# One more recurrence level in a block's first slot, and its closing products before the last slot's projection

## The chip, the cores and the metric

The kernel runs on one core of a Trainium2 chip. The metric is the device time of one execution in microseconds; a kernel's time is the median of its runs. The core has five engines with an instruction stream each: TensorE (matrix products, PE in the rows), VectorE (DVE), ScalarE (ACT), GpSimd (POOL) and SyncE (SP, which issues DMAs here). They are kept in step by semaphores alone.

## What is computed

The reference is an encoder layer over two sequences (512 and 1024 rows of 1024, taken as 1536 tokens here): a root mean square norm, a mixer, a second norm, and a feed-forward part of 16 experts which choose their tokens. The mixer multiplies the normed rows by an input matrix and gives half of the width to a Fourier transform, the other half to a gated linear recurrence of 4 heads, run forward and backward. The change touches the recurrence alone:

```
def chunked_gated_recurrence(q, k, v, logf):
    ...
        scores = jnp.einsum("bhtd,bhsd,bhtsd->bhts", qb, kb, decay)
        o = (jnp.einsum("bhts,bhsv->bhtv", scores, vb)
             + jnp.einsum("bhtd,bhdv->bhtv", qb * jnp.exp(b), state))
    ...
o = o_fwd + o_bwd
```

## The kernel before, in words

`encoder` (line 2055) runs three stages one after the other: `heads_phase` (input norm, projections, recurrence), `transform_and_output_phase` (Fourier transform, output projection, router) and `experts_phase`. Only `heads_phase` (line 255) is concerned.

It works through 12 blocks n of 512 tokens (4 heads times 3 blocks). A block has five projections (V, G, Q, ZF, ZB), each of eight contraction tiles with three products per tile (`three_products`, lines 62 to 66), and is projected in ten halves of 12 matrix products, the events "begin" and "proj". The scores between the tokens of a chunk of 128 are built level by level: level 0 is a token with itself (keys `k_sum`, line 832), level s joins neighbouring groups of 2^(s-1) tokens. For each level from 1 on, TensorE multiplies gathered keys with queries (line 846); VectorE waits for that product and then multiplies the decays into keys and queries (lines 710 to 716); ScalarE gathers the next keys into the single tile `keys` (`gather_keys`, line 510, copy in 519), and TensorE's next level waits for them (`keys_ready`, line 828). Levels 0 to 5 are gathered in the tile `near` (ScalarE in line 578, VectorE in 720), levels 6 and 7 go to `scores` directly, where ScalarE also copies `near` at level 6 (lines 588, 591, 596) and VectorE writes in 724. Behind the levels, "intra" (line 857) multiplies the scores with the values, "kt" (865) turns the keys of the two directions, ScalarE copies them (602), and "u" (872) makes each chunk's addition to the state of the recurrence, copied by ScalarE in 607. "update" (734 to 739, VectorE) and "inter" (879) carry the state from chunk to chunk; "square", "ss", "rstd", "bc" (897) and "out" (761) are the norm of the head's output. "vt" (820) turns the V projection of a block two ahead of the one whose levels run, and ScalarE copies it to `v_tok` (571).

All engines follow one list, `timeline`, built in lines 338 to 369: each takes from it the events in which it has a part, in the order of the list. A block n has 8 slots (line 360). Before, slot s holds level s, in slot 0 also "u" of block n-1, then what `at_slot` has for it, "gates" (VectorE's work on finished projections), then the next one or two halves of the stream of projections (`FILL`, line 337) and `at_end`, the norm's last events. Behind slot 7 come "intra" and "kt" of the block. `take_halves` (line 322) takes a "vt" that stands next in the stream along with the halves in front of it:

```
            while stream and (count or stream[0][0] == "vt"):
```

The stream is three halves ahead when block 0 begins (`LEAD`), so that the half of slot 7 is the begin of a G projection, which has "vt" right behind it. The norm's events lie in the slots of blocks with n % 3 = 1 (one block's output: "ss" in slot 4, "bc" at the end of slot 5) and n % 3 = 0, n > 0 (two blocks' outputs: squares in slot 5, "ss" in slot 6, "bc" and "out" at the end of slot 7).

Products go to five PSUM banks: projections to the ring `PJ` (banks 0 and 1), levels and the second of "kt" and "u" in turn to the ring `SC` (2 and 3), "vt", the first of "kt" and "u", "ss", and "bc" to bank `MS` (4), "bc" 2 excepted, which goes to `SC`. TensorE waits before it writes a bank until its last content was read (line 799). At a block's end ScalarE does: the copy of "vt", the copies of "kt", the near copy of level 0 (waiting for that product), the keys copy for level 1 (`gather_keys(n, 0)`, waiting for VectorE's `kq_made`), the copies of "u". Weights come by SP's DMAs, are cast by ScalarE (line 92) a block or more ahead and completed by GpSimd (96).

Of the kernel before, what the change touches and what calls it, by code (L numbers as in the profile page):

```python
# [27 lines left out]
LEVELS = 7  # L28
# [226 lines left out]
def heads_phase(nc, x_dram, norm_mix, weights, lb_params, out_norm, identity, masks, hT_hi, hT_lo, y_dram, u_dram, fourier, y_stored):  # L255
# [11 lines left out]
    with ExitStack() as ctx:  # L267
# [46 lines left out]
        NN = HEADS * NB  # L314
# [7 lines left out]
        def take_halves(count):  # L322
            taken = []
            while stream and (count or stream[0][0] == "vt"):
                count -= stream[0][0] != "vt"
                taken.append(stream.pop(0))
                if taken[-1][0] == "proj":
                    to_gate.append(("gates",) + taken[-1][1:])
            return taken

        def take_gates():
            taken = to_gate[:]
            del to_gate[:]
            return taken

        LEAD = 3
        FILL, LAST_FILL = (1, 1, 1, 1, 1, 2, 2, 1), (2, 2, 2, 1, 1, 1, 1, 1)
        timeline = []
        for j in range(NJ):
            timeline += take_halves(2) + take_gates()  # L340
        timeline += take_halves(LEAD)
        for n in range(NN + 1):
            at_slot, at_end = ([[] for _ in range(8)] for _ in range(2))
            if n >= 1 and n % NB != 2:
                h = (n - 1) // NB
                blocks = [0] if n % NB == 1 else [1, 2]
                chunks = [(b, c) for b in blocks for c in range(CH)]
                steps = len(chunks) - 1
                turns = [chunks, chunks[::-1]]
                for i in range(0, steps, 2):  # L350
                    pair = range(i, min(i + 2, steps))
                    s = 1 + i // 2
                    at_slot[s] += [("update", h, d, k, turns[d][k]) for k in pair for d in range(2)]
                    at_slot[s + 1] += [("inter", h, d, k, turns[d][k + 1]) for k in pair for d in range(2)]
                f = 2 + (steps - 1) // 2
                at_slot[f] += [("square", h, b) for b in blocks]
                at_slot[f + 1] += [("ss", h, blocks[0])]
                at_slot[f + 2] += [("rstd", h, blocks[0])]
                at_end[f + 2] += [(kind, h, b) for kind in ("bc", "out") for b in blocks]
            for s in range(8):  # L360
                if n < NN:
                    timeline.append(("level", n, s))
                if s == 0 and n >= 1:
                    timeline += [("u", n - 1, 0), ("u", n - 1, 1)]
                timeline += at_slot[s] + take_gates()
                timeline += take_halves(FILL[s] if n < NN else LAST_FILL[s]) + at_end[s]
            if n < NN:
                timeline += [("intra", n), ("kt", n, 0), ("kt", n, 1)]
        timeline += take_halves(len(stream)) + take_gates()


# [3 lines left out]
        for ev in timeline:  # L375
            if ev[0] == "proj" or ev[0] == "level":
                ring = PJ if ev[0] == "proj" and ev != ("proj", 0, ZF) else SC
                i = ring[turn[ring] % 2]
                turn[ring] += 1
            elif ev[0] in ("kt", "u") and ev[2] == 1 or ev[0] == "bc" and ev[2] == 2:  # L380
                i = SC[turn[SC] % 2]
                turn[SC] += 1
            elif ev[0] in ("vt", "kt", "u", "ss", "bc"):
                i = MS
            else:
                continue
            fill_of[ev] = (i, fills[i])
            free_at[ev] = reads[i]
            fills[i] += 1
            reads[i] += 2 if ev[0] == "level" and ev[2] == LEVELS else 1  # L390
            read_at[ev] = reads[i]
# [33 lines left out]
        def filled(eng, ev):  # L425
            i, m = fill_of[ev]
            eng.wait_ge(bank_filled[i], m + 1)
# [20 lines left out]
        with nc.Block(no_gpsimd_drain=True) as block:  # L448
# [45 lines left out]
            def _(act):  # L494
# [55 lines left out]
                for ev in timeline:  # L550
                    kind = ev[0]
                    if ev == ("proj", 0, V):
                        continue
                    if ev == ("proj", 0, G):
                        act.wait_ge(dve_step, 1)
                        nc.scalar.activation(lbw[:, 1], lbw[:, 0], ACT.Exp).then_inc(lb_exp, 1)
                        act.wait_ge(const_set, 2)
                    if kind == "proj":
                        _, n, j = ev
                        take_projection(ev)  # L560
                        if n % NB == NB - 1:
                            split_weights(n // NB + 1, j)
                    elif kind == "vt":
                        n = ev[1]
                        filled(act, ev)
                        act.sem_inc(sig_used[sig_of_v[n] % 2], 1)
                        if n >= NB:
                            filled(act, ("u", n - NB, 0))
                            filled(act, ("u", n - NB, 1))
                            act.wait_ge(intra_done, n - NB + 1)  # L570
                        nc.scalar.copy(v_tok[:, n % NB], bank[MS][:]).then_inc(bank_read[MS], 1)
                    elif kind == "level" and ev[2] == 0:
                        n = ev[1]
                        filled(act, ev)
                        i = fill_of[ev][0]
                        if n >= 1:
                            was_read(act, ("level", n - 1, NEAR))
                        nc.scalar.copy(near[:], near_view[i]).then_inc(bank_read[i], 1)
                        gather_keys(n, 0)
                    elif kind == "level" and ev[2] < LEVELS:  # L580
                        n = ev[1]
                        gather_keys(n, ev[2])
                        if ev[2] == NEAR + 1:
                            i = fill_of[ev][0]
                            act.wait_ge(intra_done, n)
                            was_read(act, ("level", n, NEAR))
                            for j, keys_of in enumerate(STRIPS):
                                nc.scalar.copy(scores[keys_of, :, keys_of], near[keys_of])
                            for j, keys_of in enumerate(STRIPS):
                                queries = STRIPS[j ^ 1]  # L590
                                copied = nc.scalar.copy(scores[keys_of, :, queries], bank[i][keys_of, :, queries])
                            copied.then_inc(bank_read[i], 1)
                    elif kind == "level":
                        filled(act, ev)
                        i = fill_of[ev][0]
                        nc.scalar.copy(scores[0:P // 2, :, P // 2:], bank[i][0:P // 2, :, P // 2:]).then_inc(bank_read[i], 1)
                    elif kind == "kt":
                        _, n, d = ev
                        filled(act, ev)
                        k_tok_unused(act, ev, d)  # L600
                        i = fill_of[ev][0]
                        nc.scalar.copy(k_tok[:, d], bank[i][:]).then_inc(bank_read[i], 1)
                    elif kind == "u":
                        _, n, d = ev
                        filled(act, ev)
                        i = fill_of[ev][0]
                        nc.scalar.copy(kq[n % NB][:, KF if d == 0 else KB].rearrange("p (c v) -> p c v", c=CH),
                                       bank[i][:]).then_inc(bank_read[i], 1)
                    elif kind == "square":
                        _, h, b = ev  # L610
                        for d in range(2):
                            act.wait_ge(inter_done[d], last_inter[(h, min(b, 1))][d])
                        k_tok_unused(act, ev, b // 2)
                        nc.scalar.activation(k_tok[:, b // 2], o_acc[b][:], ACT.Square).then_inc(squared, 1)
                    elif kind == "ss":
                        filled(act, ev)
                        i = fill_of[ev][0]
                        count = 1 + (ev[2] > 0)
                        nc.scalar.activation(rms[:, 0:count], bank[i][:, 0, 0:count * CH].rearrange("p (b c) -> p b c", c=CH),
                                             ACT.Sqrt, scale=1.0 / P, bias=eps[:]).then_inc(bank_read[i], 1)  # L620
# [1527 lines left out]
```

## Time and profile before

| | |
|---|---|
| median of 3 runs | 2583.38 us (2582.35 to 2585.03) |
| profiled execution, its own time | 2586.09 us |
| its span | 2584.3 us |
| TensorE busy, share of the span | 2527.5 us, 98% |
| VectorE busy | 1649.1 us, 64% |
| ScalarE busy | 1370.7 us, 53% |

The span runs from the first to the last instruction of the profiled execution, its own time has what lies around that as well. A busy TensorE is one with a product in its pipeline; where it waits for another engine, its row in the timeline carries that wait in brackets with the instruction that ended it. Times in rows are microseconds from the start of the span, durations of single instructions too where not marked as ns. A product in full fp32 counts as two instructions (so that the 16 of a level are 32). The heads stage has its levels between 66 and 529 us.

### The profile page before, as it was taken

The page shows a single profiled execution, that of the slowest core. Times are in us where ns is not written, and L with a number is a line of the kernel's source. Part 1 is how long each engine was busy: PE and PEld are TensorE (multiplying, and loading weights), DVE is VectorE, ACT ScalarE, POOL GpSimd, SP SyncE. Part 2 cuts the span into 40 slices and gives each one's busy share as a digit, 9 for nine tenths or more (in the row PEclk, how much of TensorE's full clock was granted, in tenths as well). Part 3 has the DMA queues.
Part 4 walks back from the last instruction along what each step waited for, and adds up shares of the span by engine and source line. Part 5 has one row for each costly group of instructions (what it writes and reads, how often), then busy time and mean ns, then how long its engine had stood idle before and what let it go on. Part 6 is the DMA issues. An engine that isn't in the chain of part 4 may idle for free.

```text
span 2584.3 us, 45433 instructions
## 1 busy us (share of the span) xinstructions
PE 2527.5 (98%) x18658; PEld 2286.5 (88%) x18658; DVE 1649.1 (64%) x1927; ACT 1370.7 (53%) x1559; POOL 264.7 (10%) x238
## 2 busy tenths in 40 slices
PE   7999999999996999999999999999999999999998
PEld 6787877788876999999999999999999999999997
DVE  6455555435377766767666676766767666676767
ACT  6434353424445555655556555555555556555556
POOL 3102020101101010110101001010010101101010
PEclk9999999999997999999999999999999999999999
DMA  4101010126327676766757667676776767667677
GB/s 157 30 18 55 2 54 2 57 98 227 133 105 288 238 251 224 259 237 231 263 215 263 225 254 252 227 252 230 249 251 228 252 227 253 238 239 255 223 257 277
DMA packets 62486, 503.73 MB, mean 195 GB/s; under 512 B 7568, under 2 KB 8080, under 8 KB 37808
## 3 DMA queue, kind: packets, MB, share of 16 engines
q1 hardware_dynamic: 46224, 448.88, 47.7%
q0 software_dynamic: 16160, 53.38, 6.9%
q8 instruction: 77, 1.26, 0.2%
q14 instruction: 25, 0.20, 0.0%
HBM read 465.07 MB, written 37.22 MB: 194 GB/s over the span
## 4 chain that ended last, share of the span: by engine, by line
PE 67%; DVE 1%; ACT 1%; issue 0%; DMA 0%; POOL 0%; DVEq 0%; POOLq 0%; ACTq 0%
PE up_banks_b L1982 15%; PE up_banks_a L1982 15%; PE up_banks_b L1985 6%; PE up_banks_a L1985 6%; PE up_banks_b L2002 2%; PE up_banks_b L2000 2%; PE up_banks_b L2001 2%; PE up_banks_b L1999 2%; PE up_banks_b L2003 2%; PE up_banks_a L2003 2%; PE up_banks_a L2000 2%; PE up_banks_a L2002 2%; PE up_banks_a L1999 2%; PE up_banks_a L2001 2%; PE up_banks_b L1980 1%; PE up_banks_a L1980 1%
## 5 line engine op out<-in xcount | busy, mean ns | idle before, releaser
L1805 DVE TENSOR_TENSOR big_lo<-ew_raw,big_hi 128x4096 fp32r<-128x4096 f32 x192 | 849.6, 4425 | 419.4 <-ACT big_hi L1645 419.2
L1645 ACT CAST big_hi<-ew_raw 128x4096 fp32r<-128x4096 f32 x192 | 697.4, 3632 | 506.8 <-PE up_banks_a L1982 224.2
L1982 PE MATMUL up_banks_b<-x_parts,big_hi 128*128 128x384 f32 x2048 | 582.9, 356 | 0.0
L1982 PE MATMUL up_banks_a<-x_parts,big_hi 128*128 128x384 f32 x2016 | 573.8, 356 | 0.0
L1985 PE MATMUL up_banks_b<-x_parts,big_lo 128*128 128x192 f32 x1792 | 449.0, 251 | 0.0
L1985 PE MATMUL up_banks_a<-x_parts,big_lo 128*128 128x192 f32 x1764 | 442.0, 251 | 0.0
L1982 PEld LDWEIGHTS up_banks_b<-x_parts,big_hi 128*128 128x128 f32 x2048 | 370.9, 189 | 0.0
L1982 PEld LDWEIGHTS up_banks_a<-x_parts,big_hi 128*128 128x128 f32 x2016 | 365.1, 189 | 0.6
L1985 PEld LDWEIGHTS up_banks_b<-x_parts,big_lo 128*128 128x128 f32 x1792 | 341.4, 191 | 0.0
L1985 PEld LDWEIGHTS up_banks_a<-x_parts,big_lo 128*128 128x128 f32 x1764 | 336.1, 191 | 0.6
L64 PE MATMUL bank<-big_hi,w_hi 128*128 128x512 f32 x576 | 236.8, 411 | 0.0
L66 PE MATMUL bank<-big_hi,w_lo 128*128 128x512 f32 x576 | 225.7, 392 | 0.0
L65 PE MATMUL bank<-big_lo,w_hi 128*128 128x512 f32 x576 | 225.2, 391 | 0.0
L713 DVE TENSOR_TENSOR kq<-kq,decay 128x512 f32<-128x512 f32 x84 | 58.0, 691 | 180.2 <-PE bank L846 180.2
L1631 POOL DMA_INDIRECT residual<-table,this_token x15 | 24.2, 1614 | 1428.3 <-DVE yp L1913 1428.3
L66 PEld LDWEIGHTS bank<-big_hi,w_lo 128*128 128x128 f32 x576 | 108.4, 188 | 24.2
L64 PEld LDWEIGHTS bank<-big_hi,w_hi 128*128 128x128 f32 x576 | 108.5, 188 | 22.4
L65 PEld LDWEIGHTS bank<-big_lo,w_hi 128*128 128x128 f32 x576 | 108.7, 189 | 19.2
L519 ACT COPY keys<-kq 128x512 f32<-128x512 f32 x84 | 55.7, 663 | 112.5 <-DVE kq L715 111.9
L96 POOL TENSOR_TENSOR w_lo<-w_raw,w_hi 128x512 fp32r<-128x512 f32 x48 | 73.1, 1537 | 410.4 <-ACT w_hi L92 410.1
L1666 ACT CAST h_parts<-ups 128x384 fp32r<-128x384 f32 x128 | 65.4, 511 | 78.4 <-DVE ups L1871 78.4
L1999 PE MATMUL up_banks_b<-big_hi,h_parts 128*128 128x512 f32 x256 | 101.0, 394 | 0.0
(308 smaller groups left out, 4092.5 us busy)
## 6 DMA issues: line engine op xcount, KB each, us to landing
ew_raw<-in_expert_weights SPq DMA_DIRECT2D x192, 2048.0 KB, 7.8
w_raw<-in_w_heads SPq DMA_DIRECT2D x48, 256.0 KB, 2.8
x_in<-in_x SPq DMA_DIRECT2D x12, 512.0 KB, 4.6
x_d<-in_x POOLq DMA_DIRECT2D x12, 512.0 KB, 4.0
residual<-x_d POOLq DMA_DIRECT2D x12, 512.0 KB, 2.9
ffn_in<-h_and_xT_d POOLq DMA_DIRECT2D x12, 512.0 KB, 2.9
ew_raw<-residual SPq DMA_DIRECT2D x12, 512.0 KB, 5.2
tab<-in_tables POOLq DMA_DIRECT2D x10, 512.0 KB, 7.3
```

What stands on the lines that cost most here:

```text
L64: nc.tensor.matmul(out, w_hi, x_hi, start=start, stop=False, skip_group_check=True)
L65: nc.tensor.matmul(out, w_hi, x_lo, start=False, stop=False, skip_group_check=True)
L66: return nc.tensor.matmul(out, w_lo, x_hi, start=False, stop=stop, skip_group_check=True)
L1645: nc.scalar.copy(w_hi[:, c % RING], raw[:, c % RAW]).then_inc(hi_done, 1)
L1805: nc.vector.tensor_tensor(w_lo[:, c % RING], raw[:, c % RAW], w_hi[:, c % RING].bitcast(F32), ALU.subtract).then_inc(lo_done, 1)
L1982: last = nc.tensor.matmul(out[:, 0:2 * CAP], hi, x[:, k], start=n == 0, stop=n == KT - 1, skip_group_check=True)
L1985: nc.tensor.matmul(out[:, ALL_HI], lo, x[:, k, ALL_HI], start=False, stop=False, skip_group_check=True)
L1999: nc.tensor.matmul(s_bank[i], h[:, t, S_HI], hi, start=a, stop=False)
L2000: nc.tensor.matmul(s_bank[i], h[:, t, H_S_LO], hi, start=False, stop=False)
L2001: nc.tensor.matmul(s_bank[i], h[:, t, S_HI], lo, start=False, stop=b)
L2002: nc.tensor.matmul(p_bank[i], h[:, t, H_P_BOTH], hi, start=a, stop=False)
L2003: last = nc.tensor.matmul(p_bank[i], h[:, t, H_P_BOTH], lo, start=False, stop=b)
```

## The change

Level 0 and level 1 stand in slot 0, level s+1 in slot s up to level 7 in slot 6. "intra" and both "kt" stand at the front of slot 7. "bc" of block 1 takes its bank from the ring `SC`, as that of block 2 does. ScalarE does the keys copy of level 0 ahead of the near copy.

```
+        LEVELS_AT = ((0, 1),) + tuple((level,) for level in range(2, LEVELS + 1)) + ((),)
...
             for s in range(8):
                 if n < NN:
-                    timeline.append(("level", n, s))
+                    timeline += [("level", n, level) for level in LEVELS_AT[s]]
                 if s == 0 and n >= 1:
                     timeline += [("u", n - 1, 0), ("u", n - 1, 1)]
+                if s == 7 and n < NN:
+                    timeline += [("intra", n), ("kt", n, 0), ("kt", n, 1)]
                 timeline += at_slot[s] + take_gates()
                 timeline += take_halves(FILL[s] if n < NN else LAST_FILL[s]) + at_end[s]
-            if n < NN:
-                timeline += [("intra", n), ("kt", n, 0), ("kt", n, 1)]
...
-            elif ev[0] in ("kt", "u") and ev[2] == 1 or ev[0] == "bc" and ev[2] == 2:
+            elif ev[0] in ("kt", "u") and ev[2] == 1 or ev[0] == "bc" and ev[2] >= 1:
                 i = SC[turn[SC] % 2]
...
                     elif kind == "level" and ev[2] == 0:
                         n = ev[1]
+                        gather_keys(n, 0)
                         filled(act, ev)
                         i = fill_of[ev][0]
                         if n >= 1:
                             was_read(act, ("level", n - 1, NEAR))
                         nc.scalar.copy(near[:], near_view[i]).then_inc(bank_read[i], 1)
-                        gather_keys(n, 0)
```

## Rows read from the trace of the kernel before

**Rows 1.** The page: busy time, share of the span and instructions of each engine.
```profile
PE 2527.5 (98%) x18658; PEld 2286.5 (88%) x18658; DVE 1649.1 (64%) x1927; ACT 1370.7 (53%) x1559; POOL 264.7 (10%) x238
```

**Rows 2.** Busy time of each engine in the heads stage: stretch, its length, busy (instructions), clock, DMA.
```profile
66.00:535.00 469.00, 465.13 (x5467) 374.06 (x5466) 243.50 (x516) 198.59 (x390) 57.20 (x44) 1.00 0.10 32
```

**Rows 3.** Waits of TensorE, 66 to 535: waited for, us in total, times, longest.
```profile
PE bank L897 <- ACT v_tok L571: 2.5, 3, 0.8
PE bank L846 <- ACT keys L519: 0.9, 3, 0.3
PE bank L872 <- ACT k_tok L602: 0.3, 1, 0.3
```

**Rows 4.** TensorE's timeline, end of block 4: start, us, what, [idle before <- releaser].
```profile
257.74 0.60 PE L820 MATMUL bank<-ident_b,sig 128*128 128x128 f32 x4
258.17 1.06 PE L857 MATMUL o_acc<-scores,v_tok 128*128 128x128 f32 x8
259.17 1.09 PE L865 MATMUL bank<-ident_b,kq 128*128 128x128 f32 x8
260.19 0.46 PE L846 MATMUL bank<-q,k_sum 128*32 128x32 f32 x32
260.60 2.04 PE L872 MATMUL bank<-v_tok,k_tok 128*128 128x128 f32 x16
...
265.31 0.54 PE L846 MATMUL bank<-kq,keys 128*32 128x32 f32 x32
```

**Rows 5.** ScalarE's timeline, start of block 0.
```profile
67.03 0.59 ACT L571 COPY v_tok<-bank 128x512 f32<-128x512 f32 x1 [2.60 <-PE bank L820]
67.51 0.27 ACT L578 COPY near<-bank 128x128 f32<-128x128 f32 x1
67.67 0.88 ACT L519 COPY keys<-kq 128x512 f32<-128x512 f32 x1
```

**Rows 6.** TensorE's timeline, start of block 0.
```profile
66.31 0.60 PE L820 MATMUL bank<-ident_b,sig 128*128 128x128 f32 x4
66.84 0.46 PE L846 MATMUL bank<-q,k_sum 128*32 128x32 f32 x32
```

**Rows 7.** ScalarE's timeline, block 4, slot 1: keys for level 2.
```profile
228.82 0.67 ACT L519 COPY keys<-kq 128x512 f32<-128x512 f32 x1
```

**Rows 8.** TensorE's timeline, block 4, slot 2: level 2.
```profile
229.64 0.46 PE L846 MATMUL bank<-kq,keys 128*32 128x32 f32 x32 [0.30 <-ACT keys L519]
```

**Rows 9.** TensorE's timeline, block 3, slot 6: level 6 and "ss".
```profile
205.47 0.46 PE L846 MATMUL bank<-kq,keys 128*32 128x32 f32 x32
205.74 0.76 PE L889 MATMUL bank<-ones,k_tok 128*32 128x1 f32 x64
```

**Rows 10.** ScalarE's timeline, end of block 4: the copy of "vt".
```profile
258.53 0.59 ACT L571 COPY v_tok<-bank 128x512 f32<-128x512 f32 x1 [3.00 <-PE bank L820]
```

**Rows 11.** TensorE's timeline, end of block 3: both "bc" and "intra".
```profile
216.98 2.05 PE L897 MATMUL bank<-ident_b,o_rstd 128*128 128x128 f32 x16 [0.84 <-ACT v_tok L571]
218.87 1.06 PE L857 MATMUL o_acc<-scores,v_tok 128*128 128x128 f32 x8
```

**Rows 12.** VectorE's timeline, end of block 3: both "out".
```profile
218.24 0.69 DVE L761 TENSOR_TENSOR gate<-gate,bank 128x512 f32<-128x512 f32 x1 [3.43 <-PE bank L897]
219.14 0.69 DVE L761 TENSOR_TENSOR gate<-gate,bank 128x512 f32<-128x512 f32 x1 [0.20 <-PE bank L897]
```

**Rows 13.** ScalarE's timeline, block 3, slots 5 and 6: squares, and copies into the scores.
```profile
201.35 1.08 ACT L614 ACTIVATE k_tok<-o_acc 128x512 f32<-128x512 f32 x2
...
207.85 1.21 ACT L588 COPY scores<-near 32x128 f32<-32x128 f32 x4
209.08 1.06 ACT L591 COPY scores<-bank 32x128 f32<-32x128 f32 x4
```

**Rows 14.** ScalarE's timeline, block 5, slot 2: keys for level 3.
```profile
270.60 0.62 ACT L519 COPY keys<-kq 128x512 f32<-128x512 f32 x1 [2.66 <-DVE kq L715]
```

**Rows 15.** TensorE's timeline, block 5, slot 3: level 3.
```profile
272.07 0.46 PE L846 MATMUL bank<-kq,keys 128*32 128x32 f32 x32
```

More of the change, by code:

```diff
@@ L337, in heads_phase @@
         FILL, LAST_FILL = (1, 1, 1, 1, 1, 2, 2, 1), (2, 2, 2, 1, 1, 1, 1, 1)
+        LEVELS_AT = ((0, 1),) + tuple((level,) for level in range(2, LEVELS + 1)) + ((),)
         timeline = []
@@ L361, in heads_phase @@
                 if n < NN:
-                    timeline.append(("level", n, s))
+                    timeline += [("level", n, level) for level in LEVELS_AT[s]]
                 if s == 0 and n >= 1:
                     timeline += [("u", n - 1, 0), ("u", n - 1, 1)]
+                if s == 7 and n < NN:
+                    timeline += [("intra", n), ("kt", n, 0), ("kt", n, 1)]
                 timeline += at_slot[s] + take_gates()
                 timeline += take_halves(FILL[s] if n < NN else LAST_FILL[s]) + at_end[s]
-            if n < NN:
-                timeline += [("intra", n), ("kt", n, 0), ("kt", n, 1)]
         timeline += take_halves(len(stream)) + take_gates()
@@ L379, in heads_phase @@
                 turn[ring] += 1
-            elif ev[0] in ("kt", "u") and ev[2] == 1 or ev[0] == "bc" and ev[2] == 2:
+            elif ev[0] in ("kt", "u") and ev[2] == 1 or ev[0] == "bc" and ev[2] >= 1:
                 i = SC[turn[SC] % 2]
@@ L573, in _ @@
                         n = ev[1]
+                        gather_keys(n, 0)
                         filled(act, ev)
@@ L578, in _ @@
                         nc.scalar.copy(near[:], near_view[i]).then_inc(bank_read[i], 1)
-                        gather_keys(n, 0)
                     elif kind == "level" and ev[2] < LEVELS:
```

## The prediction

> **What bounds the kernel now.** I read the page's busy shares first: TensorE is busy for 98% of the span [rows 1]. The change touches only the heads stage, so next came the busy times of that stretch: from 66 to 535 us TensorE is busy 465.13 of 469 us at a granted clock of 1.00, which is its higher level, 2.4 GHz; VectorE and ScalarE are busy about half [rows 2]. A faster helper engine is worth nothing there; what counts is only when TensorE waits. Its list of waits has three lines in this stretch: 2.5 us on the copy of the turned values (three times, at the "bc" product), 0.9 us on the copy of the keys (three times, at a level product), 0.3 us on the copy of turned keys (once) [rows 3]. Together that is 3.7 us, the most that a mere reordering can win. Then I read the timeline of TensorE around the end of a block, and ScalarE beside it.
>
> At the end of block 4 TensorE issues, without a wait, "vt" at 257.74, "intra" at 258.17, both "kt" at 259.17, level 0 at 260.19, both "u" from 260.60 for 2.04; then follows the next half projection, and level 1 at 265.31 [rows 4]. The reader is to see how much lies between "vt" and level 1: 7.57 us. In that time ScalarE copies the values, two turned keys, the near tile, and the keys that level 1 needs.
>
> **The parts.** (a) *Levels 0 and 1 in one slot, "intra" and "kt" moved ahead of slot 7's half.* ScalarE runs the events in the order of the timeline. The begin of slot 7 (half a G projection) is always followed by "vt", which comes along behind it. The order becomes "vt", level 0, level 1, "u". ScalarE does the copy of "vt" first and only then the keys copy of level 0, on which level 1's product waits. The edit that puts this copy ahead of the near copy gets it past the near copy (0.16 us, from 67.51 to 67.67 [rows 5]), not past the copy of the values. The keys' other conditions are early: the keys of the next block are made in slot 6 and 7, before the last half of slot 7.
>
> The trace has the new neighbours once, at the stage's start: "vt" at 66.31, level 0 at 66.84 [rows 6]; ScalarE's value copy at 67.03, its next instruction at 67.51, the keys copy of 0.88 us [rows 5]. From "vt", T: the value copy starts at T+0.72, what follows it 0.48 later, at T+1.20, the keys are done at T+2.08; from there to a level product it is 0.15 us, by a level that waited for keys: copy from 228.82 for 0.67 us, product at 229.64 [rows 7, 8]. So level 1 starts at T+2.23. TensorE is ready for it at T+0.53 plus one level of 0.27 (205.47 to 205.74 [rows 9]), at T+0.80. Wait: 1.43 us. At the end of block 4 the value copy starts at 258.53, 0.79 behind "vt" [rows 10], which makes the wait 1.50; and with "vt" taking 0.43 to its neighbour, as there [rows 4], TensorE is ready at T+0.70 and the wait is 1.60. I take 1.5, from the row of the same kind of block end, between the ends 1.4 and 1.6. It happens wherever "vt" is directly ahead of the levels: "vt" is copied 11 times in the stage behind the first, 3 of them have "bc" in between, so 8 times: **+12.0 us** (11.2 to 12.8).
>
> What is queued behind: level 0's and 1's products and "u" on TensorE, on ScalarE the near copy, then the wait for VectorE before the next keys, then the two "u" copies. Level 2 comes both "u" (2.04) and a half after level 1, and from one level to the next even the half alone is enough, part (f) below.
>
> (b) *The three block ends with "bc" (behind blocks 3, 6 and 9).* With "bc" 1 in a bank of the level ring, it no longer waits for the value copy: -0.84 each [rows 11]. But now levels 0 and 1 take exactly the two banks of the two "bc", and wait for VectorE's "out" products. Those end 1.95 and 2.85 us after the first "bc" starts (218.24 and 219.14, 0.69 each [rows 12]), plus 0.15: levels at +2.10 and +3.00. "bc" takes 1.89 (216.98 to 218.87), so without a wait they would start at +1.89 and +2.16. So 0.84 us comes back. Net 0 (from -0.84 if "out" comes in time to +0.3, if VectorE is late; three times: -2.5 to +0.9). The keys copy is hidden here by 1.89 us of "bc".
>
> (c) *The last block's wait on turned keys* (0.33) goes, as a half now lies between "kt" and "u": **-0.3 us**.
>
> (d) *The wait of 0.30 on keys, three times*, at level 2 of blocks 4, 7 and 10. It is ScalarE that is late there, with a table load, a sigmoid and two weight casts ahead of the keys copy; these stay at the front of slot 1, and now level 3 follows them in place of level 2. It stays. Level 1's strided product takes 0.54 where others take 0.46 [rows 4, 8], and no longer lies ahead of this wait: **+0.2 us**.
>
> (e) *The work itself.* No product is added or removed. The small products stand in as many groups between halves as before, 97. Only neighbours change: a level beside whole-tile products takes 0.41 (260.19 to 260.60 [rows 4]), beside small ones 0.27 [rows 9]. Level 0 gains this, level 1 gets it. Cost nothing, with 0.14 per block either way: -1.7 to +1.7 us.
>
> (f) *Levels 6 and 7 a slot earlier.* ScalarE's eight copies into the scores (1.21 and 1.06 us) now come in slot 5, ahead of the two squares of 1.08 in blocks 3, 6 and 9 [rows 13]. Squares then end some 6.2 us into slot 5, "ss" is issued at about 6.75: hidden by half a microsecond. From one level to the next with one half between, keys are done at 271.22 and used at 272.07 [rows 14, 15]: 0.85 us of slack, enough. SP's stores and GpSimd's weight parts are not moved past anything that waits; the weights are cast a block ahead. Nothing.
>
> Sum: 12.0 + 0 - 0.3 + 0.2 + 0 = +11.9 us. The heads stage ends behind TensorE, and what follows starts when it is over, so all of it counts. The profiled execution took 2586.09 us (span 2584.30), 2.7 above the median of the runs, 2583.38; I expect 2598.0 for its like and **2595.3** for the median.
>
> By the Trainium skill's page "ScalarE: Activation LUTs", section "What ACT_TABLE_LOAD costs", an instruction with immediate scale and bias takes 186 ns + 0.833 ns per element, an estimated 612 ns at 512 elements for any pattern. By this the wait would be a quarter of a microsecond shorter; the trace disagrees for the first keys copy (0.88) and agrees for the plain ones (0.59).
>
> **The rivals.** *The keys come in time.* If ScalarE's keys copy for the next block were done before level 1 needs it (T+0.80), part (a) would cost nothing, and the sum is -0.1 us, 2583.3; with "out" in time too and the good ends of (e), -2.5 - 1.7 - 0.3 + 0.2 = -4.3, 2579.1. This is the not-slower side: its place is the row of level 1, its point is whether the copy starts before T-0.2. For it speaks that the keys are made long before; against it the event order, in which "vt" cannot be overtaken, and its copy that starts at T+0.72. 9%.
>
> *The keys copy is as short as its later kin* (0.62 [rows 14]): 0.26 less, 8 times, 2.1 us less: 2593.2. Against it: 0.88 at its only place shown here. 5%.
>
> *Further waits behind the shifted queues.* The "ss" waits for squares behind the eight copies, level 2 for a late copy, level 1 for a VectorE held up by "out". If (f) costs 0.3 us in each of 12 blocks, +3.6: 2598.9. For it: ScalarE's queue in slot 5 is full for 6 us; against it: the slacks above. 14%.
>
> The forecast itself has 72%.
>
> **How the numbers follow.** Low end of the parts: 11.2 - 2.5 - 0.3 + 0.2 - 1.7 = +6.9, 2590.3. High: 12.8 + 0.9 + 0.2 + 1.7 = +15.6, 2599.0, and the further waits push to 2601. I give 2589.5 to 2601; the case in which the keys come in time is what lies outside. A measurement of this kernel can tell about 0.2%, 5.2 us, from no change. Slower than 2588.5: the forecast and the two slower rivals together 91%, of which 1% lies below 2588.5: 90%. Within: 7% (that 1% and two thirds of the first rival), faster: 3%, its last third.
>
> **What would show it.** In the profile after: TensorE's level products with a wait on the keys copy, 11 in all or more, eight of them near 1.4 us, at the first level with keys; on ScalarE the keys copy directly behind the value copy; the wait on the value copy gone; two waits on VectorE's gate product near 0.2 and 0.6 us at three block ends; the last 0.33 gone. If the eight waits are absent, step (a) is wrong, and if the stage's end (535) moves by much less than the total, the carry-over to the end is.

## The result, and the profile after

The changed kernel takes 2589.78 us (median of 16 runs, 2587.35 to 2591.24), the kernel before 2584.70 us (16 runs beside it). The ratio is 1.0019, 95% interval 1.0012 to 1.0025: 5.1 us slower. The forecast was 11.9 us slower, 2595.3 us, with a range that began at 2589.5. The sign and the eight main waits came as forecast; the work itself, put at nothing, came out 5.3 us cheaper, and the block ends with "bc" won 1.2 us where nothing was expected. That 2589.78 still lies inside the range, 0.3 us above its low end, is luck: the range was built on three runs of the kernel before with a median of 2583.38, and its 16 runs here have 2584.70. The change of 5.1 us lies below the +6.9 that the low ends of the parts add up to. Experiments led to a version of the same schedule at 2574.26 us, faster than both.

TensorE's waits in the heads stage after the change (waited for, us in total, times, longest):

```profile
PE bank L847 <- ACT keys L520: 11.4, 11, 1.4
PE bank L847 <- DVE gate L762: 1.3, 3, 0.4
```

Before, the keys cost 0.9 us in three waits [rows 3]. Now there are eleven, and the wait on the value copy is gone, as is the last one on turned keys. Three waits on VectorE's "out" are new. The profile counts such a wait from the modelled end of the instruction before it, which is later than the moment at which the next could have been issued; distances of starts are the fuller measure, and this document goes by them.

TensorE's timeline at the end of block 4, to be held against [rows 4] (start, us, what, idle before and releaser):

```profile
257.58 0.40 PE L66 MATMUL bank<-big_hi,w_lo 128*128 128x512 f32 x1
257.81 1.06 PE L858 MATMUL o_acc<-scores,v_tok 128*128 128x128 f32 x8
258.70 1.04 PE L866 MATMUL bank<-ident_b,kq 128*128 128x128 f32 x8
259.50 0.48 PE L64 MATMUL bank<-big_hi,w_hi 128*128 128x512 f32 x1
259.81 0.39 PE L65 MATMUL bank<-big_lo,w_hi 128*128 128x512 f32 x1
...
262.32 0.60 PE L821 MATMUL bank<-ident_b,sig 128*128 128x128 f32 x4
262.84 0.46 PE L847 MATMUL bank<-q,k_sum 128*32 128x32 f32 x32
264.58 0.54 PE L847 MATMUL bank<-kq,keys 128*32 128x32 f32 x32 [1.28 <-ACT keys L520]
265.05 2.05 PE L873 MATMUL bank<-v_tok,k_tok 128*128 128x128 f32 x16
266.86 0.48 PE L64 MATMUL bank<-big_hi,w_hi 128*128 128x512 f32 x1
```

ScalarE's timeline there:

```profile
263.11 0.59 ACT L572 COPY v_tok<-bank 128x512 f32<-128x512 f32 x1 [2.69 <-PE bank L821]
263.59 0.84 ACT L520 COPY keys<-kq 128x512 f32<-128x512 f32 x1
264.33 0.27 ACT L580 COPY near<-bank 128x128 f32<-128x128 f32 x1
```

The order is that of the forecast: value copy 0.79 after "vt", keys copy 0.48 later, done at 264.43, level 1 at 264.58. From level 0 to level 1 are 1.74 us where 0.27 would do. The excess over 0.27 at the eight places where "vt" stands directly ahead of the levels (the start of the stage and seven block ends without "bc") is 1.39, 1.39, 1.46, 1.59, 1.47, 1.59, 1.46 and 1.58, together 11.9 us.

Just as plain is what I had not forecast: "intra" and "kt" on their own, between two halves, take 259.50 - 257.81 = 1.69 us, where at the block's end they took 2.02 (258.17 to 260.19 [rows 4]). Below, a "group" is a run of such small products between two halves.

The end of block 3, TensorE and then VectorE, against [rows 11, 12]:

```profile
221.31 1.95 PE L898 MATMUL bank<-ident_b,o_rstd 128*128 128x128 f32 x16
223.22 0.46 PE L847 MATMUL bank<-q,k_sum 128*32 128x32 f32 x32
224.11 0.54 PE L847 MATMUL bank<-kq,keys 128*32 128x32 f32 x32 [0.43 <-DVE gate L762]
```

```profile
222.47 0.69 DVE L762 TENSOR_TENSOR gate<-gate,bank 128x512 f32<-128x512 f32 x1 [6.49 <-PE bank L898]
223.37 0.69 DVE L762 TENSOR_TENSOR gate<-gate,bank 128x512 f32<-128x512 f32 x1 [0.20 <-PE bank L898]
```

"bc" comes without a wait; level 1 starts 2.80 us after it, on the end of the second "out" (224.06), 0.62 late (0.89 behind level 0 where 0.27 would do).

As a measure of the stage I take the time from the first level 0 to the last "ss", from these rows, the first of the kernel before being in [rows 6] at 66.84. Before (its last "ss") and after:

```profile
563.74 0.71 PE L889 MATMUL bank<-ones,k_tok 128*32 128x1 f32 x64
```

```profile
66.35 0.46 PE L847 MATMUL bank<-q,k_sum 128*32 128x32 f32 x32
...
568.23 0.71 PE L890 MATMUL bank<-ones,k_tok 128*32 128x1 f32 x64
```

That is 496.90 us before and 501.88 us after, +4.98, about the whole difference. The granted clock stayed at 1.00 there in both, the 2.4 GHz level. How fine this measure is, the projections show: the 1346 steps from one projection product to the next that all but two of the kernels below have alike add up to between 307.5 and 308.3 us, so half a microsecond between two stages says little. The rest of the kernel varies more, and each stage length is from one execution; that of bc_bank_undone took 2589.62 us, the shortest of its five runs, which have a median of 2593.70. The same measure for the nine kernels below, with their medians:

| kernel | median, us | ratio to before (95%) | stage, us |
|---|---|---|---|
| before | 2584.70 | | 496.90 |
| after | 2589.78 | 1.0019 (1.0012 to 1.0025) | 501.88 |
| keys_first | 2579.82 | 0.9977 (0.9967 to 0.9987) | 490.96 |
| intra_at_end | 2584.07 | 0.9999 (0.9989 to 1.0008) | 496.20 |
| join_only | 2587.61 | 1.0011 (1.0001 to 1.0021) | 500.41 |
| vt_slot1 | 2576.96 | 0.9969 (0.9956 to 0.9981) | 489.45 |
| level0_apart | 2579.00 | 0.9981 (0.9971 to 0.9990) | 491.59 |
| near_first | 2593.65 | 1.0036 (1.0022 to 1.0050) | 507.30 |
| bc_bank_undone | 2593.70 | 1.0035 (1.0020 to 1.0049) | 505.17 |
| bc2_in_ms | 2574.26 | 0.9966 (0.9952 to 0.9980) | 487.96 |
| vt_moved_only | 2579.45 | 0.9980 (0.9970 to 0.9989) | 491.60 |

### The profile page after: what moved, and what is told of

Same layout as the page of the kernel before. It is cut to its first block, busy times and chain, and to the rows that moved or that the text cites. A ratio compares the mean times of both kernels' runs of the same rounds, so it can differ in the third digit from the quotient of the medians.

```text
span 2588.7 us, 45433 instructions
## 1 busy us (share of the span) xinstructions
PE 2524.1 (98%) x18658; PEld 2288.2 (88%) x18658; DVE 1647.8 (64%) x1927; ACT 1369.2 (53%) x1559; POOL 262.0 (10%) x238
## 4 chain that ended last, share of the span: by engine, by line
PE 67%; DVE 1%; ACT 1%; issue 0%; DMA 0%; POOL 0%; DVEq 0%; POOLq 0%; ACTq 0%
PE up_banks_b L1983 15%; PE up_banks_a L1983 15%; PE up_banks_a L1986 6%; PE up_banks_b L1986 6%; PE up_banks_b L2003 2%; PE up_banks_b L2001 2%; PE up_banks_b L2002 2%; PE up_banks_b L2000 2%; PE up_banks_a L2004 2%; PE up_banks_b L2004 2%; PE up_banks_a L2001 2%; PE up_banks_a L2003 2%; PE up_banks_a L2000 2%; PE up_banks_a L2002 2%; PE up_banks_b L1981 1%; PE up_banks_a L1981 1%
```

## The experiments

Two questions were open: what the eight waits are really worth, as the kernel lost only 5 us, and what had paid the difference.

**keys_first.** The keys copy is put ahead of the value copy in ScalarE's order.

```
                     elif kind == "vt":
                         n = ev[1]
+                        if n >= 1:
+                            gather_keys(n - 1, 0)
                         filled(act, ev)
...
                     elif kind == "level" and ev[2] == 0:
                         n = ev[1]
-                        gather_keys(n, 0)
+                        if n == NN - 1:
+                            gather_keys(n, 0)
```

> The changed kernel, but ScalarE copies the keys for level 1 of the next block ahead of the copy of the turned values. Theory W (each of the eight waits of level 1 costs TensorE 1.5 us, and nothing absorbs them): the eight waits go, but the first u product now waits about 0.25 us for the value copy, eight times: 12 - 2 = 10 us faster than the changed kernel, about 2579.8; heads stage (level 0 of block 0 to the last ss) about 492 instead of 501.9 us. Rival A (the waits are partly absorbed later, which is why the change cost only 5 us: 0.6 us each): about 5 us faster at most, 2585.

2579.82 us, 10.0 us below the changed kernel; the stage is 10.9 us shorter. With the 1.0 us of new waits at "u" that is the 11.9 us of the eight waits: they are worth their full 1.5 us each, and rival A falls. ScalarE's timeline at the end of block 4 shows the keys copied long before "vt" (257.21 here):

```profile
255.20 0.89 ACT L520 COPY keys<-kq 128x512 f32<-128x512 f32 x1
258.00 0.59 ACT L574 COPY v_tok<-bank 128x512 f32<-128x512 f32 x1 [1.91 <-PE bank L824]
258.49 0.27 ACT L583 COPY near<-bank 128x128 f32<-128x128 f32 x1
```

The wait of "u" on the value copy was smaller than I had put it: "u" starts 0.62 after level 1, against 0.47 to 0.49 without a wait, about 0.14 in place of 0.25, at seven block ends.

**vt_slot1.** "vt" leaves the block's end.

```
-            stream += proj(n, V) + [("begin", n, G), ("vt", n), ("proj", n, G)]
-            stream += [e for j in (Q, ZF, ZB) for e in proj(n, j)]
+            stream += proj(n, V) + proj(n, G) + [("begin", n, Q), ("vt", n), ("proj", n, Q)]
+            stream += [e for j in (ZF, ZB) for e in proj(n, j)]
```

> The changed kernel with vt put one slot later, behind the first half of the Q projection in slot 1, so that at the block's end neither TensorE nor ScalarE has it ahead of the levels. Theory W: the eight waits of 1.5 us go and nothing takes their place: 12 us faster than the changed kernel, about 2577.8, which is also below the kernel before; the three waits on VectorE's out products (0.6 us) stay. Rival A: about 5 us faster than the changed kernel, 2585, no different from before.

2576.96 us, 12.8 below the changed kernel, and 7.7 below the kernel before. TensorE's only waits left in the stage are those on "out":

```profile
PE bank L847 <- DVE gate L762: 1.3, 3, 0.4
```

The waits on keys in three blocks (0.3 in the list, nearly 0.4 by starts) went too: "vt" now stands ahead of that level, and TensorE works where it waited.

**intra_at_end.** keys_first, with "intra" and "kt" back at the block's end. This was to tell where the more than 5 us that the waits don't account for come from: from the number of groups of small products, or from which products are neighbours.

```
                 if s == 0 and n >= 1:
                     timeline += [("u", n - 1, 0), ("u", n - 1, 1)]
-                if s == 7 and n < NN:
-                    timeline += [("intra", n), ("kt", n, 0), ("kt", n, 1)]
                 timeline += at_slot[s] + take_gates()
                 timeline += take_halves(FILL[s] if n < NN else LAST_FILL[s]) + at_end[s]
+            if n < NN:
+                timeline += [("intra", n), ("kt", n, 0), ("kt", n, 1)]
```

> keys_first with intra and both kt put back behind the last half of slot 7, so that slot 7 has no small products of its own and each block has one group less between halves. Theory S (what costs is a seam between products of the 32-wide array tile and whole-tile ones, about 0.2 us a pair; whole-tile products between halves have no seam; before level 0 they do have one): intra and kt cost 2.0 us here against 1.7 on their own, +0.25 x 12 = 3 us, less the 8 x 0.25 of the value copy wait, which they cover: about 1 us slower than keys_first. Rival G (each group between halves costs 0.2 us, as part (e) of the prediction had it): 12 groups fewer, 2.4 us, and 2 us of cover: 4.4 us faster than keys_first.

Slower than keys_first by 4.3 us (stage 5.2). TensorE at the end of block 4:

```profile
256.91 0.60 PE L824 MATMUL bank<-ident_b,sig 128*128 128x128 f32 x4
257.35 1.06 PE L861 MATMUL o_acc<-scores,v_tok 128*128 128x128 f32 x8
258.34 1.09 PE L869 MATMUL bank<-ident_b,kq 128*128 128x128 f32 x8
259.36 0.46 PE L850 MATMUL bank<-q,k_sum 128*32 128x32 f32 x32
260.16 0.54 PE L850 MATMUL bank<-kq,keys 128*32 128x32 f32 x32 [0.34 <-ACT k_tok L606]
260.63 2.05 PE L876 MATMUL bank<-v_tok,k_tok 128*128 128x128 f32 x16
```

The reader sees a wait that neither theory had: the second "kt" holds one of the two banks of the levels' ring, and level 1, which needs it right behind level 0, waits for ScalarE's copy of it, 0.80 us from level to level instead of 0.27. Over the stage the distances from level 0 to level 1 have an excess of 6.8 us here (the last block, whose keys copy stands behind both copies of "kt", has 1.5 of it), 1.9 in keys_first; keys_first has 1.0 of waits of "u" that this one hasn't, and this one has again the last block's wait on turned keys, 0.5. Without waits the kernel is slower by 5.2 - 4.9 + 1.0 - 0.5 = 0.8 us, where seams foretold 3 and the rule of groups 2.4 faster. The rows say why it isn't faster: "intra" and "kt" take 2.01 us (257.35 to 259.36) in the group, 1.69 by themselves. Why it is so little slower, they say too: "vt" takes 0.44 to "intra" and 0.53 to level 0 in keys_first, and the first projection product behind a group takes 0.32 to the next in place of 0.23, also behind "kt" (259.50 to 259.81 above), which is 0.09 for each of the 12 groups that are gone. So rival G is out at 0.2 us a group, but a group of whole-tile products is not quite free; theory S has the sign but not the size.

**join_only.** The kernel before with level 1 behind level 0, nothing else (ScalarE's keys copy as in keys_first).

```
+        LEVELS_AT = ((0, 1), ()) + tuple((level,) for level in range(2, LEVELS + 1))
...
-                    timeline.append(("level", n, s))
+                    timeline += [("level", n, level) for level in LEVELS_AT[s]]
```

> The kernel before with one part of the change: level 1 in slot 0 behind level 0 (its keys copied ahead of the value copy); levels 2 to 7 stay in slots 2 to 7, slot 1 has no level, intra and kt stay at the block's end, the bank of bc is as before. Theory S: level 1 alone took 0.56 us between two halves, joined it adds 0.33: 12 x 0.23 = 2.8 us, and the wait for keys at level 2 of three blocks (0.37 each) goes, as nobody needs keys in slot 1: 3.9 us faster than before, stage 493.0 instead of 496.9 us. If joining is worth nothing and the gain is all in intra and kt: 1.1 us faster. The three waits on the value copy stay.

A miss: 2587.61, 3 us slower than before. Its waits:

```profile
PE bank L850 <- ACT k_tok L606: 3.4, 10, 0.3
PE bank L850 <- ACT keys L520: 3.0, 7, 1.3
PE bank L901 <- ACT v_tok L574: 2.5, 3, 0.8
PE bank L876 <- ACT k_tok L606: 0.3, 1, 0.3
```

The first line is the wait of intra_at_end; from level 0 to level 1 the excess is again 6.8 us by starts, of which the last block's 1.5 is a wait on keys. The waits on keys at level 2 of three blocks went, as expected, but levels 3 and 5 of the same blocks wait now, together 1 us more than level 2 did. Without what the two kinds of wait add (6.8 + 1.0) the stage would be about 4 us shorter than before, not 3.5 longer. So joining the levels pays only together with the move of "kt" to slot 7's front, which frees the bank in time. I had not seen that this move does this for the change.

**level0_apart.** vt_slot1 with the join undone in another way, so that no bank gets scarce: level 0 stands behind "kt" in slot 7.

```
-        LEVELS_AT = ((0, 1),) + tuple((level,) for level in range(2, LEVELS + 1)) + ((),)
+        LEVELS_AT = ((1,),) + tuple((level,) for level in range(2, LEVELS + 1)) + ((),)
...
         timeline += take_halves(LEAD)
+        timeline.append(("level", 0, 0))
...
                     timeline += [("intra", n), ("kt", n, 0), ("kt", n, 1)]
+                    timeline += [("level", n + 1, 0)] if n + 1 < NN else []
```

> vt_slot1 with level 0 of the next block taken out of slot 0 and put behind kt at the front of slot 7: as many groups between halves as before it (joining of levels 0 and 1 undone, nothing else). Theory S (seams between the 32-wide products and whole-tile ones): kt now has level 0 behind it (1.02 instead of 0.80), level 0 ends a group (0.39), and level 1 begins its group alone: 4.65 instead of 4.34 us per block for the two groups, 12 x 0.3 = 3.7 us slower than vt_slot1, about 2580.7. Theory G (only the number of groups counts): 0, 2577.0. No new wait for either.

2579.00, 2.0 slower than vt_slot1 by the medians, 2.1 by the stage. TensorE has no wait at all in this stage, and vt_slot1 has 3 x 0.62 = 1.9 us of waits on "out", which I had overlooked in the expectation; so the seams cost 2.1 + 1.9 = 4.0 us, against 3.7 expected and 0 by theory G. Of these 4.0, 3.1 lie in the groups, 0.4 in the projection products right behind them, and 0.5 in the other projection steps, which is within what these differ by from kernel to kernel. TensorE's rows at the end of block 4:

```profile
252.90 1.04 PE L868 MATMUL bank<-ident_b,kq 128*128 128x128 f32 x8
253.87 0.46 PE L849 MATMUL bank<-q,k_sum 128*32 128x32 f32 x32
254.26 0.53 PE L64 MATMUL bank<-big_hi,w_hi 128*128 128x512 f32 x1
```

and in vt_slot1:

```profile
252.91 1.04 PE L866 MATMUL bank<-ident_b,kq 128*128 128x128 f32 x8
253.71 0.48 PE L64 MATMUL bank<-big_hi,w_hi 128*128 128x512 f32 x1
...
256.61 0.46 PE L847 MATMUL bank<-q,k_sum 128*32 128x32 f32 x32
256.89 0.56 PE L847 MATMUL bank<-kq,keys 128*32 128x32 f32 x32
257.38 2.05 PE L873 MATMUL bank<-v_tok,k_tok 128*128 128x128 f32 x16
```

"kt" takes 0.80 before a whole-tile projection and 0.97 before a 32-wide level; a level takes 0.27 before another level, 0.39 before a projection.

**near_first.** The changed kernel with the order of its two ScalarE copies undone.

```
-                        gather_keys(n, 0)
                         filled(act, ev)
...
                         nc.scalar.copy(near[:], near_view[i]).then_inc(bank_read[i], 1)
+                        gather_keys(n, 0)
```

> The changed kernel with one edit undone: ScalarE copies the near tile ahead of the keys again. Theory W (ScalarE's queue behind vt sets when level 1 starts): at eight block ends the keys are 0.16 us later, +1.3; at the three with bc the near copy waits for level 0, which comes behind both bc, and the keys copy behind it: level 1 at 3.6 instead of 2.8 us after the first bc, +2.4. Together 3.7 us slower than the changed kernel, 2593.5. Rival: the order of the two copies is worth nothing, 2589.8.

2593.65 us, 3.9 slower than the changed kernel, the stage 5.4. At the end of block 3 level 1 starts at 224.98, 3.61 after the first "bc" (221.37), as expected; at the eight places with "vt" directly ahead 0.16 to 0.18 later. The rest is a block end that I hadn't counted, that of block 10, where no "vt" stands and the near copy alone delays the keys by 1.5 us:

```profile
508.11 0.54 PE L847 MATMUL bank<-kq,keys 128*32 128x32 f32 x32 [1.35 <-ACT keys L520]
```

**bc_bank_undone.** The changed kernel with the bank of "bc" as before.

```
-            elif ev[0] in ("kt", "u") and ev[2] == 1 or ev[0] == "bc" and ev[2] >= 1:
+            elif ev[0] in ("kt", "u") and ev[2] == 1 or ev[0] == "bc" and ev[2] == 2:
```

> The changed kernel with bc of block 1 back in bank MS. If the removed wait on the value copy is worth what starts show (bc started 1.0 us later than it could), and level 1 waits for the second out product either way: 3 x 1.0 = 3.0 us slower than the changed kernel, 2592.8. By part (b) of the prediction (what the bank wins, the wait on out gives back): no difference.

2593.70 us and 3.3 us more in the stage: the bank edit is worth 3 us in this kernel. The wait on "out" is the same with it and without (0.62 and 0.65 by starts), so it comes from putting level 1 behind level 0 and not from the bank, which part (b) of the prediction had tied together.

```profile
PE bank L898 <- ACT v_tok L572: 2.5, 3, 0.8
PE bank L847 <- DVE gate L762: 1.4, 3, 0.5
```

**vt_moved_only.** The kernel before with the "vt" edit of vt_slot1 alone.

> The kernel before with vt alone moved to slot 1 (as in vt_slot1), nothing of the change. Theory S + W: bc no longer waits for the value copy, 3 x 1.0 = 3 us faster than the kernel before, stage about 494 instead of 496.9 us; vt_slot1 stays 4.5 us ahead of this one, because it alone has the cheaper seams (5.5 us) less three waits on out (1.9 us) and plus the tail (0.3 us). Rival: all that vt_slot1 won lay in vt, so that this kernel is as fast as vt_slot1 (stage 489.5).

2579.45 us, 5.0 below the kernel before, 2 more than expected. The stage is 5.3 shorter: 3.0 from "bc", 1.1 from the three waits on keys (0.37 each by starts), which "vt" fills here too, and by difference 1.2 from seams of "vt", which stands no longer ahead of "intra": at the ends of blocks 1 and 4 "intra" takes 0.89 to 0.90 in place of 1.00, "kt" 0.96 to 0.97 in place of 1.02. vt_slot1 stays 2.5 us ahead of it (2.15 in the stage), not 4.5. Beyond the last wait on turned keys (0.3) nothing waits here:

```profile
PE bank L872 <- ACT k_tok L602: 0.3, 1, 0.3
```

By starts that last wait is 0.5 to 0.6 us ("kt" takes 1.37 to "u", 0.80 to a projection). So the change's own seams are worth 2.15 + 1.9 (its waits on "out") - 0.5, about 3.5 us, once "vt" is out of the way.

**bc2_in_ms.** vt_slot1 with the second "bc" in the bank that "vt" has left.

```
-            elif ev[0] in ("kt", "u") and ev[2] == 1 or ev[0] == "bc" and ev[2] >= 1:
+            elif ev[0] in ("kt", "u") and ev[2] == 1 or ev[0] == "bc" and ev[2] == 1:
```

> vt_slot1 with bc of block 2 in bank MS, which vt has left, and bc of block 1 in the ring of the levels. Level 0 and level 1 then need only the first out product: the three waits of 0.62 us on out go, the first u product waits about 0.3 us for the second out instead: 3 x 0.3 = 1 us faster than vt_slot1, about 2576.0, which only the trace can tell. Rival: the wait moves to u in full, no difference.

2574.26 us, 10 us below the kernel before. The stage is 1.5 us shorter than in vt_slot1, 1.0 expected; no wait of TensorE in it is left in the list of waits, and at the end of block 3 level 1 follows level 0 by 0.27:

```profile
216.19 0.46 PE L847 MATMUL bank<-q,k_sum 128*32 128x32 f32 x32
216.46 0.56 PE L847 MATMUL bank<-kq,keys 128*32 128x32 f32 x32
217.11 2.05 PE L873 MATMUL bank<-v_tok,k_tok 128*128 128x128 f32 x16
```

The wait on the second "out" has moved to "u": 0.65 after level 1 instead of 0.49. The medians differ by 2.7, but its five runs reach from 2571.54 to 2579.30, so the part of this that lies outside the stage is not shown to be real.

## Why the forecast was right in sign and wrong in size

The sum as forecast, and as the rows give it:

| part | forecast, us | by the rows, us |
|---|---|---|
| (a) eight waits of level 1 on the keys | +12.0 | +11.9 |
| (b) three block ends with "bc" | 0 | -1.2 |
| (c) last wait on turned keys | -0.3 | -0.5 |
| (d) three waits on keys | +0.2 | +0.1 |
| (e) the work itself | 0 | -5.3, by difference |
| sum | +11.9 | +5.0 |

**(a)** held in mechanism, place, count and size; keys_first shows that each is paid in full. vt_slot1 agrees within 0.7 us: its stage is 12.4 us shorter, and the waits that it removes are 11.9 and 1.2. The rival in which the keys come in time didn't happen, nor did that of a shorter keys copy: it took 0.84 to 0.85 us at these places after. The sentence on the Trainium skill's "ScalarE: Activation LUTs" can be closed with that: by its formula an estimated 612 ns, measured 0.84 us for this gathering pattern, and 0.59 us for the plain copies. That the estimate holds "for any pattern" was my reading of a formula in which the pattern doesn't appear, and the measured copies decide against it.

**(b)** One step that failed is the size of the removed wait: the listed 0.84 counts from the modelled end of "vt", by starts it is 1.01 (215.97 to 216.98). And level 1 starts 2.80 after "bc", not 3.00, so the new wait is 0.62. Three times 1.01 - 0.62 is 1.2 us. bc_bank_undone shows the bank edit to be worth 3 us, set against 1.9 us of waits on "out" that levels 0 and 1 side by side bring with either bank.

**(c)** held in place; its size was read off the list (0.33), and by starts it is 0.5 to 0.6: "kt" took 1.36 to "u" (532.69 to 534.05) and takes 0.80 to a projection. **(d)** is nearly nil: level 3 of blocks 4, 7 and 10 starts 0.71 behind the projection product ahead of it, where level 2 started 0.69 behind.

**(e)** is the step that made the number wrong, a term put at nothing: "The small products stand in as many groups between halves as before, 97. Only neighbours change ... Cost nothing", between -1.7 and +1.7. The number of groups is right, and the neighbours are what costs. The prediction priced only a level's own length beside one or the other neighbour, and let level 0's gain and level 1's cancel. It priced nothing for "intra" and "kt" in a place of their own; unsaid behind that stood the overhead of a lone level (0.48 for 0.27 of work) as the price of any group. But the rows show that overhead where 32-wide products and whole-tile ones meet; "intra" and "kt" are whole-tile and between two halves pay only the 0.09 behind them. At the end of block 4 before, with [rows 4]:

```profile
262.39 0.47 PE L64 MATMUL bank<-big_hi,w_hi 128*128 128x512 f32 x1
...
265.78 0.50 PE L64 MATMUL bank<-big_hi,w_hi 128*128 128x512 f32 x1
```

From "vt" to the next half it is 4.65 us (257.74 to 262.39). Level 1 starts 0.32 behind a projection product and takes 0.47 to the next, 0.56 more than the 0.23 of a step without it: 5.21. After: 1.69 (257.81 to 259.50), and 4.54 (262.32 to 266.86) less the wait of 1.47: 4.76. That is 0.45 for this block. The block ends with "bc" win 0.35 in the same way, that of block 10, without "vt", 0.27, and the start of the stage 0.21; over the stage the groups come to 4.6 us of the 5.3. Another 0.3 lies in the projection products right behind the groups, and 0.4 in the other projection steps, which is no more than these differ by between kernels. Three parts stand in rows: "kt" no longer before a level (1.02 to 0.80), "intra" no longer behind the turning "vt" (1.00 to 0.89), level 1 beside level 0. The total for (e) is a difference of the stage's length and the other parts; that neighbours decide and not the number of groups was shown by level0_apart (4.0 us for the same number of groups) and by intra_at_end (not faster with 12 fewer).

One slip in the prediction's range: its high end, 12.8 + 0.9 + 0.2 + 1.7 = 15.6, leaves out the -0.3 of (c) that the low end has. It changes nothing here.

The Trainium skill's page "TensorEngine Tiling (Array Packing)", section "Key Properties", says that changing the tiling mode, not just the tile, drains TensorE. The rows agree: "kt" costs 0.17 to 0.22 us more before a 32-wide level than before a whole-tile product, and a level 0.12 more before a projection than before a level. That the 32-wide tile, and not something else about the level products, is the reason for this is an inference from these rows and that page; no run changes the tile alone. Read ahead of the forecast, that sentence would have asked how many mode changes each order has: 16 per block before, 14 after.

**(f)** held: no wait of "ss" or of a level on the earlier score copies is in the list of waits.

The carry-over to the end held as well: +4.98 in the stage, +5.1 in the medians.

## What to carry to other kernels

When two steps are put side by side, walk the queue of every engine in the new order: here a 0.6 us copy that nobody needs for a block stood ahead of a copy that TensorE needs at once, and cost more than the edit won. When work is interleaved with a long stream, count the places where products of different array tile sizes meet before you count groups of small products. And look at the event that creates the wait, not only at its neighbours: moving "vt" by one slot gave 5 us in the old order and 12.8 in the new one.

## What was not expected of the hardware

In a stream of projections, "intra" and both "kt" (16 instructions of 128x128 in the rows) took 1.69 us with no lead-in: 0.23 us between the last projection product and "intra", the same as between two projection products. A group of 32-wide products of 0.27 us of work costs 0.48 there: it starts 0.32 behind a projection product and takes 0.39 to the next, less one step of 0.23. Behind any group the first projection product takes 0.32 to 0.34 to the next, not 0.23. Directly behind "vt" the next products are slower too: "intra" took 1.00 us there, 0.89 behind a projection or behind "bc", and the "kt" that follows 1.02 against 0.97. vt_moved_only, where "vt" stands elsewhere, has 0.89 and 0.97; what it is about "vt" that costs this, no run here shows. ScalarE's copy took 0.84 to 0.89 us where it gathers every other single element, 0.59 where it copies plainly, at the same 512 elements per partition.
